# Hybrid decoder layer on 8 cores: the sample unit's query chunks cut into parts, and the order of its state and gate transfers

### What does this kernel compute?

```python
h = x * (1.0 + scale[:, None, :]) + shift[:, None, :]
z = h @ w_in                      # q_a, k_a, v_a, g_a, q_r, k_r, v_r, g_r
...
intra = jnp.einsum('bhij,bjhe->bihe', s, vf)
inter = jnp.einsum('bihd,bhde->bihe', qf, Sf) * q_decay[None, :, :, None]
S_new = jnp.exp(log_gamma * L)[None, :, None, None] * Sf + jnp.einsum(
    'bjhd,bjhe->bhde', kf * k_decay[None, :, :, None], vf)
...
y = mixed @ w_out
r = (DEEPNORM_ALPHA * x + gate[:, None, :] * y).astype(jnp.float32)   # then LayerNorm
```

### What does the change do?

Each of the five chunks is cut into parts of 3, 3 and 2 matmuls, and one part stands behind each of the steps 0 to 14. ScalarE empties bank 7 at steps 3, 6, 9, 12 and 15. On the SyncE queue, the load for a slot comes one step later than before: slice 9 is asked for behind store 2, and so on up to slice 15 behind store 8. The eight gate row transfers stand one each ahead of stores 8 to 15.

```diff
-    S_CHUNK_AT = [3, 6, 8, 11, 13]
+    S_PARTS = [(0, 3), (3, 6), (6, 8)]
...
+        def part_of_chunk(index, part):
+            kind, i = CHUNKS[5][index]
+            if part == 0:
+                e.wait_ge(a_T, t_at(5, index) - 1)
+                wait_h(5)
+            for kc in range(*S_PARTS[part]):
+                wt = wsb["q"][:, kc, i * 128:(i + 1) * 128] if kind == "q" else wsb["ka"][:, kc, :]
+                ins = e.matmul(bank(7), wt, hTg[1][:, kc, :], start=kc == 0, stop=kc == 7)
+            if part == 2:
+                ins.then_inc(t_T, 1)
...
-                    if it in S_CHUNK_AT:
-                        index = S_CHUNK_AT.index(it)
-                        e.wait_ge(a_T, t_at(5, index) - 1)
-                        project_T(5, index, 7)
+                    if it < 15:
+                        part_of_chunk(it // 3, it % 3)
...
-                    if it - 2 in S_CHUNK_AT:
-                        evacuate_T(5, S_CHUNK_AT.index(it - 2), 7)
+                    if it >= 3 and it % 3 == 0:
+                        evacuate_T(5, it // 3 - 1, 7)
...
-            elif k == 1:
-                e.wait_ge(v_gy0, SM)
-                e.wait_ge(v_gy, SM)
-                for j in range(8):
-                    e.dma_start(out=gbc[j:128:8, :], in_=g18[2:18, :]).then_inc(d_gbc, 16)
-                return
...
+        def load_sample_gate(j):
+            if j == 0:
+                e.wait_ge(v_gy0, SM)
+                e.wait_ge(v_gy, SM)
+            e.dma_start(out=gbc[j:128:8, :], in_=g18[2:18, :]).then_inc(d_gbc, 16)
...
             if u == SM:
-                load_gate(1)
                 for it in range(16):
                     if it == 6:
                         load_x(u + 1)
+                    if it >= 8:
+                        load_sample_gate(it - 8)
                     e.wait_ge(v_Snw, it + 1)
                     e.dma_start(out=srs[:, it, :], in_=Ssl[it % NSL]).then_inc(d_so[it % NSL], 16)
-                    if 1 <= it <= 16 - NSL:
-                        load_state(it - 1 + NSL)
+                    if 2 <= it < 2 + 16 - NSL:
+                        load_state(it - 2 + NSL)
```

### Where does the old version spend its time?

One profiled execution on the slowest core, in us unless ns is written; L12 is line 12 of the kernel. 1 busy time (PEld: TensorE's weight loads), 2 busy tenths in 40 slices (PEclk: granted clock), 3 DMA queues, 4 the chain that ended last, 5 costly groups with the idle time before them and its releaser, 6 DMA issues.

```text
span 764.9 us, 13864 instructions; the slowest of 8 cores (760.1 to 764.9 us)
## 1 busy us (share of the span) xinstructions
PE 627.3 (82%) x4180; PEld 310.1 (41%) x4180; DVE 548.2 (72%) x1408; ACT 328.8 (43%) x525; POOL 286.4 (37%) x188
## 2 busy tenths in 40 slices
PE   0154756399999999998998889499999999999973
PEld 0021322144444544444445444154444454454431
DVE  0001452387898898899898549488798898899987
ACT  0040214045544664443556444445544564444531
POOL 3001012054444444454447015244444454445442
PEclk9998778599999999999999879699999999999987
DMA  8999998579873233323636658752262232222331
GB/s 150 190 180 172 195 260 118 28 221 184 101 209 73 84 115 84 77 80 115 213 98 170 184 197 169 81 196 78 65 199 79 78 107 81 77 77 77 97 91 55
DMA packets 67092, 97.61 MB, mean 128 GB/s; under 512 B 43689, under 2 KB 49065, under 8 KB 64443
## 3 DMA queue, kind: packets, MB, share of 16 engines
q1 hardware_dynamic: 60219, 81.52, 42.0%
q0 software_dynamic: 6800, 15.21, 13.0%
HBM read 79.54 MB, written 24.38 MB: 136 GB/s over the span
## 4 chain that ended last, share of the span: by engine, by line
PE 53%; DMA 14%; DVE 12%; another core or an unknown queue 9%; issue 6%; ACT 3%; SPq 2%; DVEq 1%; ACTq 0%
PE ps L308 28%; PE ps L344 10%; PE ps L325 7%; DMA gbc<-g 5%; DMA xt<-wout 3%; PE ps L332 2%; DMA mixT<-mixed 2%; PE ps L370 2%; DMA tabt<-tabs 1%; ACT Eb L687 1%; DVE rA L769 1%; DVE sg L784 1%; DVE rc L806 1%; DVE Sst L947 1%
## 5 line engine op out<-in xcount | busy, mean ns | idle before, releaser
L344 PE MATMUL ps<-wog,mixT 128*128 128x512 bf16 x528 | 124.5, 390 | 7.0 <-DVE g L961 4.1
L1033 POOL TENSOR_TENSOR qkr<-rA,rB 128x1024 bf16<-128x1024 f32 x33 | 83.3, 2523 | 105.3 <-DVE rB L777 105.3
L1014 POOL TENSOR_TENSOR ot<-ot,lnb_bc 128x1024 f32<-128x1024 f32 x32 | 75.6, 2362 | 95.2 <-ACT ot L661 60.4
L1020 POOL TENSOR_TENSOR scr<-scr,smalls_s 128x1 f32<-128x1 f32 x33 | 44.8, 1357 | 164.5 <-DVE scr L839 162.3
L308 PE MATMUL ps<-wsb_ga,hT 128*128 128x512 bf16 x264 | 66.8, 399 | 28.0 <-DVE ot L816 25.7
L344 PEld LDWEIGHTS ps<-wog,mixT 128*128 128x128 bf16 x528 | 52.3, 100 | 72.3 <-issue 13.7
L325 PE MATMUL ps<-hT,wsb_q 128*128 128x512 bf16 x256 | 63.7, 396 | 7.4 <-ACT hT L602 6.6
L308 PE MATMUL ps<-wsb_vr,hT 128*128 128x512 bf16 x264 | 65.2, 391 | 5.4 <-DMA wsb_vr<-w_vr 5.4
L308 PE MATMUL ps<-wsb_gr,hT 128*128 128x512 bf16 x264 | 65.4, 393 | 3.2 <-DMA wsb_gr<-w_gr 3.2
L308 PE MATMUL ps<-wsb_kr,hT 128*128 128x512 bf16 x264 | 65.1, 391 | 2.1 <-DMA wsb_kr<-w_kr 2.1
L641 ACT COPY qkrT<-ps 128x1024 bf16<-128x1024 bf16 x33 | 33.5, 1014 | 76.1 <-PE ps L332 76.1
(11 more groups left out here) (142 smaller groups left out, 1102.2 us busy)
## 6 DMA issues: line engine op xcount, KB each, us to landing
xT_s<-xT SPq DMA_DIRECT2D x8, 2048.0 KB, 10.5
xt<-xp SPq DMA_DIRECT2D x32, 512.0 KB, 4.5
yp<-ot SPq DMA_DIRECT2D x31, 512.0 KB, 2.7
tabt<-tabs SPq DMA_DIRECT2D x33, 128.0 KB, 4.2
wog<-wada POOLq DMA_DIRECT2D x2, 1024.0 KB, 17.9
sld<-wada POOLq DMA_DIRECT2D x2, 1024.0 KB, 44.5
cch<-wada POOLq DMA_DIRECT2D x2, 1024.0 KB, 51.3
sld<-srT SPq DMA_DIRECT2D x8, 256.0 KB, 5.1
```

Source lines behind the costliest of these rows:

```text
L344: ins = e.matmul(bank(2 + nh), mixT[:, kc, :], wog[:, kc, nh * 512:(nh + 1) * 512], start=kc == 0, stop=kc == 7)
L1014: e.tensor_tensor(o, o, lnb_bc[:], ALU.add).then_inc(p_yout, 1)
L1020: e.tensor_tensor(rsl, vpl, smalls[:, 16:17], ALU.pow).then_inc(p_rsl, 1)
L1033: e.tensor_tensor(qkr[:].rearrange("p h d -> p (h d)"), rA[:], rB[:], ALU.add).then_inc(p_qk, 1)
```

### How fast was the old version?

| | before |
|---|---|
| median of 3 runs | 769.42 us (764.54 to 769.6) |
| the profiled execution's own time | 766.47 us |
| its span (slowest core) | 764.9 us |
| spans of the eight cores | 760.1 to 764.9 us |
| PE busy | 627.3 us, 82% |
| DVE busy | 548.2 us, 72% |
| ACT busy | 328.8 us, 43% |
| DMA moved | 97.61 MB, mean 128 GB/s |
| chain that ended last | PE 53%, DMA 14%, DVE 12%, SyncE's queue 2% |

### Faster or slower?

New time over old: 0.9921, so faster.

The kernel after takes 761.8 us (median of 15 runs, 759.17 to 768.25) and the kernel before 767.83 us (median of 15 runs in the same comparison). The ratio is 0.9921, 95% interval 0.9905 to 0.9938, so 4.8 to 7.3 us were saved.

A forecast was written before the change was run, and what follows sets the result against it. The SyncE queue bounds the state steps, then TensorE: 15.5 us of work, 17 to 18 with gaps, ends them near 442 instead of 447.6 us, 5 to 6 us less, kept to the end: 763.5 us, between 758.5 and 769.0.

The forecast's parts named there:

- The queue sets the pace: In the sample unit's state steps no engine is full; the SyncE queue's order of stores and late loads sets the time.
- The first store: At the start of the state steps, it waits some 4 us for nothing behind eight gate rows' issue, 5.74 us.
- The pace: Late slice loads: with a third store running, the wait per slice falls by about a third, saving some 4 us.
- TensorE then becomes the limit: In the state steps after the change, about 15.5 us of TensorE work, 17 to 18 with gaps, ends them near 442 us.
- The clock recovered: TensorE in the state steps: two chunks back at 1.90 us save 3.4 us, half-clock state matmuls some 1.5 us.
- DMA contention: DMA engines, already 0.79 busy at 265 GB/s, may give back some of the gain; no size given.
- The way to the other side: TensorE starves between parts, half clock all sixteen steps: 35 us, 6 us more, ending at 775 us; slower by over 1% 0.07.

### Why the prediction held, and the step of it that did not

The forecast was 763.5 us, 5 to 6 us less; measured were 761.8 us and 4.8 to 7.3 us less. The main cause is the order of work on the SyncE queue: with the gate rows and the late loads moved, and the chunks left whole, the kernel took 0.9898 (0.9857 to 0.9939) and in a second comparison 0.9912 (0.988 to 0.9945) of the time before, as much as the whole change with its 0.9921 (0.9905 to 0.9938). Where a length of the sixteen steps is given, it is from the first to the last state update, the mean of the eight cores of one profile.

- **"The queue sets the pace" was right.** Each move alone shortened the sixteen steps from 28.0 us: to 24.2 us with only the gate rows moved and to 25.3 us with only the loads moved, and to 22.5 us with both. With only the chunks cut they took 28.4 us and the kernel 1.0009 (0.9987 to 1.0031).
- **The first store, forecast 4 us earlier, came 3.4 us earlier** (4.8 us behind the first update's matmul before, 1.3 after). The forecast took it from the one core on which the issue of the eight gate rows lasted 5.74 us; on the seven others it lasted 4.89 to 5.01 us.
- **The pace, forecast to give 4 us, gave 4.1 us.** The last slice was asked for 23.9 us into the steps before and 16.3 us after, 7.6 us less, of which 3.4 us are the start's. With the loads alone moved, and the start as before, it was asked for at 20.1 us, 3.8 us earlier. Before, the queue waited for the store just ahead of the newest one, so two were in flight; now it lets three run. The Trainium skill, "DMA: Bandwidth & Descriptors", section "Anatomy of one DMA — SWDGE (gpsimd) path", says that the DMA engines do not wait on semaphores and that a wait is held by the issuing sequencer before dispatch. The trace of the kernel before agrees: on one core the queue issued nothing for 4.2 us until a store had landed, 5.85 us after its issue, and the next store, written behind the load that waited, left only after that load.
- **"TensorE then becomes the limit" was wrong on seven cores of eight.** The prediction added up TensorE's work from 5.4 us behind the first update on, 15.5 us, gave 17 to 18 us with gaps, and put the end of the steps there. On the same core that stretch then took 16.80 us with 14.76 us of work. (The sum of 15.5 us was taken up to 449 us, 1.4 us past the last update, and TensorE was busy all of these 1.4 us.) After the change the chain of waits at the end of the steps still ran through a store that lands (6.11 us on one core) and the slice behind it (4.26 us) on seven cores; only on the core with the shortest steps, 20.4 us, did it run through TensorE. In the mean TensorE had 18.8 us of work in steps of 21.4 us. The two limits lie close together, and so a sum over the wrong one came near: that is luck. It gave 5 to 6 us where the steps became 6.7 us shorter, 6.1 us on the core that was summed up.
- **The clock recovered, first by the slices that come earlier and then by the parts.** It was 0.76 in the steps before and 1.00 on all eight cores after, and TensorE's busy time for the same matmuls fell from 24.0 to 18.8 us in the mean. With only the gate rows moved it was 0.86, with only the loads moved 0.83, with both moves and whole chunks 0.88 and 0.92 in two profiles, and with only the chunks cut 0.77. With all three it was 1.00 and 0.97. The Trainium skill, "TensorE: Matmul & The Clock Gate", section "HAM oscillation — how this bites in real kernels", tells of waits for DMA that let the clock fall again each time. That fits the rise with slices that come earlier, but it is not all: with both moves made and the chunks whole, the clock was below 1.00 on 14 of 16 cores, on one of them at 0.50 from 419 to 421 us, where TensorE was busy all the time. What made it fall there was not found. The projection behind the steps, eight matmuls, took 1.73 us at full clock on three cores before and up to 1.76 us on six after, and 2.69 us or more on the others. The time from the last update to the end fell from 316.4 to 315.4 us in the mean; that the clock is the cause of this is not shown.
- **DMA contention gave something back, as said, but little.** With 261 GB/s in the steps instead of 209 (means of the eight cores), the last slice took 3.5 to 4.7 us to land instead of 2.9 to 3.1, and the time from asking for it to the last update grew from 4.1 to 5.0 us.
- **The way to the other side**, half clock through all the steps, because TensorE starves between short parts, did not come. A fall to half clock did, once: in a second profile of the whole change one core of eight had a mean clock of 0.79 and took 24.1 us, where the others took 20.6 to 21.6 us. But TensorE did not starve there, it was busy 22.6 of the 24.1 us.

What stays open: the profiles put the gain at 6.7 us in the steps and 1.0 us behind them, 7.7 us in all, a little above the upper end of the interval, 7.3 us. What the parts add is open too: the steps are 0.5 to 1.2 us shorter with them than with the two moves alone, and the kernel's time does not show it. Cores reach the first step between 413.7 and 425.3 us in one execution of the kernel after, more than the change is worth, and the slowest core sets the time; that this spread takes the rest was not tested. Nor was it tried what each move does beside the parts.

### What carries over to other kernels?

On a queue that issues in order, a wait in front of a load is also a wait in front of all that is written behind it: put transfers that nobody needs soon behind the last load that somebody waits for, and let a load wait for an older store, with newer ones already out (here two newer ones instead of one gave 2.7 us). When a granted clock is low, look first for the wait that starves the engine: cutting the engine's work finer did not lift it here as long as the slices came late (0.77), and feeding it earlier did (0.88 to 0.92 without any cut); only then did the cut bring the rest (0.97 to 1.00). And where a core arrives at the changed stretch with several us of scatter, measure the length of the stretch on every core.

### What did the runs show of the hardware that was not expected?

- A core can run its matmuls back to back and stay at half clock. With the two moves and whole chunks, one core was busy 8.00 us of 8.00 at 0.50, from 426 to 434 us, and had the full clock only from about 438 us on. Before, it had kept the full clock through an idle time of about 1 us and lost it between 423.5 and 426 us, where it was busy 2.23 of 2.50 us, with small matmuls of 8 columns among the large ones. With all three edits another core was busy 4.00 of 4.00 us at 1.00, then 3.25 of 4.00 us while the clock fell, and 8.20 of the next 8.40 us at 0.50.
- Issuing one gate row transfer of 64 KB took the queue mostly 0.50 to 0.60 us, where a slice of 256 KB was mostly asked for in 0.33 to 0.44 us: the smaller transfer was not the cheaper one to issue. The 256 KB stores that stand between gate transfers took 0.53 to 0.54 us, with one of 1.35 us, and 0.33 to 0.38 us elsewhere on that core in most cases.
